# Modulation weights laid out so that each load reads runs of 1 KB

## The edit

A block's run per partition is no longer contiguous: layer 0's columns from 2048 on, and all of layer 1's, lie in DRAM row after row, and a load takes 256 columns (1 KB of float32) out of each of 8 rows. The rows of one partition are 16 KB apart in layer 0 and 24 KB apart in layer 1. The first four blocks of layer 0 stay as they are, as do the buffers, the order of the work and the bytes.

```diff
--- before.py
+++ after.py
@@ -1689,7 +1689,11 @@
 
             def ada_ld(l, blk, bw, w_free):
                 free(w_free)
-                wv = d_wada[l][:, blk * 8 * bw:(blk + 1) * 8 * bw].rearrange("p (k n) -> p k n", n=bw)
+                if l == 0 and blk < 4:
+                    wv = d_wada[l][:, blk * 8 * bw:(blk + 1) * 8 * bw].rearrange("p (k n) -> p k n", n=bw)
+                else:
+                    c0 = 0 if l else 2 * D
+                    wv = d_wada[l][:, 8 * c0:].rearrange("p (k n) -> p k n", k=8)[:, :, blk * bw - c0:(blk + 1) * bw - c0]
                 home, sem = ada_home(l, blk)
                 pool.dma_start(out=home, in_=wv).then_inc(*landed(sem, l, blk))
 
@@ -1937,7 +1941,7 @@
     zperm = attn_chan_perm()
     shared = {"rope": rope, "mask": mask, "perm": np.concatenate([perm_matrix(), np.tile(np.eye(32, dtype=np.float32), (4, 1))], 1)}
     for l in range(DEPTH):
-        shared["wada%d" % l] = by_partition(f(inputs["w_ada"][l]), [0, 512, 1024, 1536] + list(range(2048, 6 * D + 1, 256)) if l == 0 else range(0, 6 * D + 1, 256))
+        shared["wada%d" % l] = by_partition(f(inputs["w_ada"][l]), [0, 512, 1024, 1536, 2048, 6 * D] if l == 0 else [0, 6 * D])
         vec = np.zeros((128, NV), np.float32)
         vec[:, 0:8] = col_layout(f(inputs["g_pre_mix"][l]))
         vec[:, 8:16] = col_layout(f(inputs["g_post_mix"][l]))
```

## What the kernel has to compute

```python
for l in range(DEPTH):                                   # DEPTH = 2
    mod = jax.nn.silu(c) @ w_ada[l] + b_ada[l]           # (BATCH, 6144)
    sh1, sc1, gt1, sh2, sc2, gt2 = [m[:, None, :] for m in jnp.split(mod, 6, axis=-1)]
    modc = jax.nn.silu(c_ctx) @ w_ada[l] + b_ada[l]
    h = rms_norm(x, g_pre_mix[l]) * (1.0 + sc1) + sh1
    y, yc = token_mixer(h, hc, w_in[l], ...)
    x = x + gt1 * rms_norm(y, g_post_mix[l])
    h = rms_norm(x, g_pre_ffn[l]) * (1.0 + sc2) + sh2
    x = x + gt2 * rms_norm(conv_ffn(h, w_up[l], w_ffn_dw[l], w_down[l]), g_post_ffn[l])
```

## Baseline

| | |
|---|---|
| time, median of 3 | 1849.73 us |
| profiled execution: its own span, slowest of 8 cores | 1856.7 us |
| spans of the cores | 1825.0 to 1856.7 us |
| TensorE busy over the span | 1678.5 us, 90% |
| modulation loads issued | 44, from 3.9 to 428.3 us |
| TensorE busy, 300 to 400 us | 82.79 of 100 us; DMA share 0.81 |
| TensorE busy, 460 to 1857 us | 1324.78 of 1397 us; DMA share 0.43 |
| GpSimd's time for one issue | 564 ns for a modulation load, 537 ns for `wout` (2 MB of bf16) |
| from issue to landing, median | 8.2 us for a modulation block of 512 KB of bf16, 5.8 us for `wup` of the same size |

### Its profile

The page is one execution under the profiler, slowest core; times in us unless marked ns, Lnnn a source line. Parts: engine busy times, 40 slices in busy tenths (PEclk is TensorE's granted clock), DMA queues, the critical chain, the costliest instruction groups (busy, mean ns, idle before and its releaser), DMA issues.

```text
span 1856.7 us, 35504 instructions; the slowest of 8 cores (1825.0 to 1856.7 us)
## 1 busy us (share of the span) xinstructions
PE 1678.5 (90%) x11696; PEld 897.8 (48%) x11696; DVE 1097.0 (59%) x2160; ACT 955.9 (51%) x1754; POOL 627.1 (34%) x633
## 2 busy tenths in 40 slices
PE   1796998877999999999999999988779999999997
PEld 1453544544555544655544444444435555445543
DVE  1342554678888822899722235467768885158941
ACT  2531767766765523555532325788756553135521
POOL 2130312434454333333332222223344443334423
PEclk9898999878999999999998788989979999999999
DMA  9748787876496442444222434722337663245512
GB/s 191 168 75 144 133 161 146 184 169 160 92 191 114 71 114 80 103 69 69 47 80 80 81 85 94 147 76 90 97 97 163 111 113 76 108 115 90 85 52 80
DMA packets 63922, 204.33 MB, mean 110 GB/s; under 512 B 7424, under 2 KB 19328, under 8 KB 62208
## 3 DMA queue, kind: packets, MB, share of 16 engines
q0 software_dynamic: 27072, 103.96, 34.3%
q1 hardware_dynamic: 36672, 98.11, 16.5%
HBM read 268.03 MB, written 37.97 MB: 165 GB/s over the span
## 4 chain that ended last, share of the span: by engine, by line
PE 76%; DMA 7%; DVE 5%; ACT 5%; issue 4%; POOL 2%; DVEq 0%; SPq 0%; POOLq 0%; ACTq 0%
PE psf L1095 75%; DVE BIG L1428 3%; DMA BIG<-wada 2%; DMA XT<-x 2%; ACT TMP L1271 2%; PE psf L1117 1%; DMA BIG<-u 1%; ACT BIG L1271 1%; ACT HT L1271 1%; POOL STAT L1675 1%; DVE TMP L1428 1%; DMA XT<-xs_scratch 1%; ACT XN L1271 1%; DMA u<-BIG 0%; POOL XT L1747 0%
## 5 line engine op out<-in xcount | busy, mean ns | idle before, releaser
L1095 PE MATMUL psf<-HT,BIG 128*128 128x386 bf16 (+5 forms) x4960 | 913.9, 344 | 11.0 <-DVE XN L1420 3.2
L1095 PEld LDWEIGHTS psf<-HT,BIG 128*128 128x128 bf16 x4960 | 484.5, 99 | 408.1 <-issue 66.7
L1095 PE MATMUL psf<-BIG 128*128 128x512 bf16 (+7 forms) x4392 | 630.0, 327 | 55.3 <-ACT BIG L1271 26.0
L1428 DVE SCALAR_TENSOR_TENSOR BIG<-psf,VEC,BIG 128x448 f32<-128x448 f32 (+4 forms) x968 | 583.1, 626 | 58.0 <-ACT BIG L1271 20.4
L1095 PEld LDWEIGHTS psf<-BIG 128*128 128x128 bf16 (+2 forms) x4392 | 293.2, 100 | 382.8 <-issue 157.7
L1271 ACT ACTIVATE BIG<-psf,VEC 128x384 f32<-128x384 f32 (+2 forms) x484 | 284.3, 589 | 270.9 <-PE psf L1095 268.4
L1271 ACT ACTIVATE TMP<-psf 128x512 f32<-128x512 f32 (+1 forms) x164 | 97.0, 592 | 371.3 <-PE psf L1095 367.7
L1675 POOL TENSOR_TENSOR STAT<-STAT,NHALF 128x1 f32<-128x1 f32 x138 | 86.5, 628 | 484.0 <-DVE STAT L1425 482.8
L1771 POOL TENSOR_TENSOR BIG<-BIG 128x1152 bf16<-128x1152 bf16 (+1 forms) x88 | 197.3, 2242 | 153.1 <-DVE BIG L1428 152.9
L1271 ACT ACTIVATE BIG<-psf 128x512 bf16<-128x512 f32 (+4 forms) x371 | 200.6, 593 | 69.9 <-PE psf L1095 56.0
L1747 POOL TENSOR_TENSOR XT<-XT,TMP 128x512 f32<-128x512 f32 x136 | 172.9, 1290 | 54.9 <-DVE TMP L1428 54.7
(11 more groups left out here) (82 smaller groups left out, 923.1 us busy)
## 6 DMA issues: line engine op xcount, KB each, us to landing
BIG<-wup POOLq DMA_DIRECT2D x88, 512.0 KB, 5.8
xs_scratch<-XT SPq DMA_DIRECT2D x52, 512.0 KB, 3.0
XT<-xs_scratch SPq DMA_DIRECT2D x51, 512.0 KB, 3.7
BIG<-wada POOLq DMA_DIRECT2D x40, 512.0 KB, 8.2
XT<-x SPq DMA_DIRECT2D x32, 512.0 KB, 7.4
BIG<-win POOLq DMA_DIRECT2D x28, 512.0 KB, 6.6
BIG<-wdn POOLq DMA_DIRECT2D x22, 512.0 KB, 6.0
BIG<-u SPq DMA_DIRECT2D x32, 270.0 KB, 6.2
```

Of the source, the lines that this page charges most:

```text
L1095: return pe.matmul(out, lhsT, rhs, start=start, stop=stop, skip_group_check=True)
L1428: return dve.scalar_tensor_tensor(out=out, in0=in0, scalar=s, in1=in1, op0=op0, op1=op1)
```

## Expected

Up to about 440 us, just-in-time modulation loads with little slack were taken to bound the kernel, with TensorE nearly always busy behind. To 1850 us, layer 1's loads add 7 us and layer 0's 1 us: 1858 us, range 1848 to 1882.

## On the chip

Slower: a run takes 1.1% more time than it did.

The changed kernel took 1867.23 us (median of 4, 1865.27 to 1874.75) against 1850.52 us for the kernel before on the same chip: a ratio of 1.0106, 95% interval 1.0082 to 1.013, about 17 us slower.

What follows compares the result with a forecast made beforehand.

Steps and rivals of the forecast that it cites:

- The mechanism forecast: Modulation weight loads, to about 440 us: they arrive just in time with little slack; a delay there is not earned back.
- the sign: Whole kernel: faster by over 0.5% 0.05, within 0.5% 0.48, slower 0.47.
- The cost of a piece: Casting queue: 64 short packets per engine at 68 ns each, 4.4 us, about 0.9 us more per load.
- about a third, 7 us: Layer 1's 24 loads: TensorE waits for only a few, so about a third of 21 us is passed on, 7 us.
- GpSimd's issue: Issue of a modulation load on GpSimd: taken as unchanged at 0.56 us, since one four times as large takes 0.54.
- The 1 us for layer 0's loads: Layer 0's 16 changed blocks: their shorter runs add 1 us to the kernel.
- The strongest way to the other side: No slowdown over 0.5%: cost goes by bytes, or the 0.9 us disappears in attention's waits; time stays at 1850 us.
- The far side's saturation: Casting queue: pieces of 100 ns, 6.4 us a load, would saturate it and cost 25 us or more.

## Review

### Why the prediction held in direction and range, and was half the size

The cause of the slowdown is that the modulation loads, above all layer 1's, arrive later than the fixed order allows for, so that TensorE waits: 17.9 us for these weights where it waited 3.4 (means over the cores). Up to the point where the loss is complete, 17.4 us, TensorE's idle time grew by 11.0 us, as its wait for the u rows became 4.5 us shorter, and the busy time of the same matmuls by 6.4, at a lower granted clock. The prediction said 1858 us, 8 us slower, in a range of 1848 to 1882; measured were 1867.23, against 1850.52 before.

- The mechanism forecast, loads that arrive just in time with little slack and a delay that isn't earned back, was right. The loss stands complete when the first FFN weights are issued, 432.4 us before and 449.9 after. From there to the end the changed kernel needs 1,403 us, and six of the cores before needed 1,401. The prediction was less sure of the sign: it held no change over 0.5% as likely as a slowdown, 0.48 to 0.47, and its own 1858 us is a change of 0.4%. Measured was 1.06%, with an interval of 0.82 to 1.3.
- The cost of a piece was about right: 68 ns was read from short packets of the queue that doesn't cast, 0.9 us more per load. Measured were 1.1 us, from the casting queue's share.
- What was too small is the term "about a third, 7 us" for layer 1, of the 21 us if every load passed its delay on. The third rested on an argument, that TensorE waits for only a few of the loads, and on no sum. With layer 1's loads alone changed the kernel was 1.26% slower, 23 us at 1842.8, about the whole sum. Three things were left out. A load's landing grew by 2.0 us, not by its packets' 1.1. The delay isn't spread evenly over 24 loads: it falls on loads that meet others on the queues. With layer 1's loads alone changed, on the core that waited longest, the load issued at 255.14 us beside the gates, x and `wout` took 26.01 us, and TensorE waited 15.53 us for it alone. A share of an average doesn't show such a load. And the waits cost a second time through the clock: behind that wait the granted clock was 0.50, and twenty matmuls took 1.58 us that had taken 1.08 in the kernel before at 1.00.
- The clock was in no term of the prediction. From the last input weights to the first FFN weights the granted clock was 0.90 before and 0.87 after (means over the cores), and TensorE's busy time 152.0 and 156.9 us. That the waits lower the clock is read from the order of events; no run changed the one without the other.
- The prediction counted pieces only, not where they lie. With the same number of 1 KB runs, but a partition's eight runs 64 bytes apart, the kernel was 0.50% slower in place of about 1.0%, at no less busy time of the casting queue. So about half of the loss hangs on the layout in DRAM, and doesn't show in the packets' time but in how late the loads land, 9.4 us in place of 10.1. Whether it is the distance between a partition's rows, the partitions' longer stride, or only another moment at which the loads meet others, was not separated.
- The prediction left GpSimd's issue as it is. It grew from 561 to 891 ns. Holding GpSimd 1.11 us before each of the 40 issues in the kernel before cost 0.49%, so 0.33 us is worth about 3 us by proportion, an estimate: a smaller part of the miss. The Trainium skill says in DMA: Bandwidth & Descriptors, section on the anatomy of one DMA, that many descriptors can be emitted before the incremental cost shows up. Here it did show, if small: 748 ns for 512 runs and 891 for 1,024, against 561 for 128.
- The 1 us for layer 0's loads was near in size by luck. With these alone changed the kernel was 0.17% slower, 3 us, an interval that touches zero. It is a difference of two effects that the prediction didn't see: TensorE waited 9 us more for the weights and 8 us less for the u rows near 160 us. Those come by the other queue; that short pieces let that queue through sooner fits this, but was not tested by itself.
- The strongest way to the other side, that cost goes by bytes or disappears in the attention's waits, fell: the bytes didn't change, the time did. The far side's saturation, at 100 ns a piece and 25 us, did not come about either: the two queues rose from 78% to 90% of the engines' time in 140 to 460 us on the core that lost most.

The Trainium skill gives, in DMA: Bandwidth & Descriptors, section Specifications, 512 bytes as the smallest transfer for line rate. The runs here are 1 KB read and 512 bytes written, not below that, and still a load took 1.1 us more of every engine and landed 2.0 us later; the measurement decides.

### What to carry to other kernels

When a transfer is cut into shorter runs, price the packets from the trace's own short packets, and expect the landing to grow by more than that. Then look not at the average load but at the ones issued among large others, just ahead of a matmul in a fixed order: with two buffers and a just-in-time order, one such load here held TensorE for 15.53 us. Count the slower matmuls behind a wait as well: 6.4 of the 17.4 us were busy time. A contiguous run per partition for every block, laid out once on the host, was worth 1% of the kernel.

### What the runs showed of the hardware that was not expected

- GpSimd's issue of a casting load grew with its runs: 561 ns with 128, 748 with 512, 891 with 1,024 (means over the cores of their medians).
- 1,024 runs of 1 KB took about the same time of the casting queue with a partition's runs 64 bytes apart as 16 or 24 KB apart (37.2% of 1851.0 us against 36.5% of 1864.5), but the slowdown was half as large.
- Behind a wait of 15.53 us TensorE's granted clock was 0.50, and twenty 128x65 matmuls took 1.58 us, 1.08 at a granted clock of 1.00.
- Short pieces on one queue went with shorter waits on the other: TensorE's wait for the u rows fell from 13.1 us to 5.4 with layer 0's loads in short runs, and stayed at 12.7 with layer 1's alone.
